# Routing of the sample tokens packed onto 128 partitions, two heads in each group of 32

### Which function is being tuned?

```python
PEER_HEADS, PEER_NKEYS, PEER_TOPK, PEER_QDIM = 8, 128, 16, 256

def peer_ffn(x, w_q, sub_keys, u, v):
    ...
    q = (xt @ w_q).reshape(n, PEER_HEADS, 2, PEER_QDIM // 2)
    s = jnp.einsum('nhcd,hckd->nhck', q, sub_keys).astype(jnp.float32)
    s1, i1 = lax.top_k(s[:, :, 0], PEER_TOPK)
    s2, i2 = lax.top_k(s[:, :, 1], PEER_TOPK)
    cand = (s1[..., :, None] + s2[..., None, :]).reshape(n, PEER_HEADS, PEER_TOPK * PEER_TOPK)
    cidx = (i1[..., :, None] * PEER_NKEYS + i2[..., None, :]).reshape(n, PEER_HEADS, PEER_TOPK * PEER_TOPK)
    top, sel = lax.top_k(cand, PEER_TOPK)
    eidx = jnp.take_along_axis(cidx, sel, axis=-1)
    gate = jax.nn.softmax(top, axis=-1)
    ...
        a = jax.nn.gelu(jnp.einsum('nhkd,nd->nhk', u[ek], xk).astype(jnp.float32), approximate=False)
        return jnp.einsum('nhk,nhkd->nd', (gk * a).astype(v.dtype), v[ek])
```

### What was edited?

For tile 2 the scores of half-head 4q+i go to partitions 32q to 32q+31 of one PSUM bank, so that each group of 32 partitions holds two heads (four half-heads). Every later operation of that routing works on 128 partitions and a quarter of the elements per partition, or a quarter of the instructions where there is one per half-head or head. The results then already lie where the expert slots want them, and eight small copies become two; the four copies of x to `xs` stay. The number of ticks and their weights follow the shorter list of work, spread over the same windows. Tiles 0 and 1 run as before.

```diff
     nc, step = k.nc, k.dve_steps
-    HC, r, v = 2 * PH, ROWS[t], k.nc.vector
+    packed = t == 2
+    H, r, v = (PH // 4 if packed else PH), 128, k.nc.vector
+    HC = 2 * H
     s = k.sbuf(name + "_s", [128, HC, NK], ctx=ctx)
...
-    PIECE = 4
-    SCORE_TICKS, COPY_TICKS = 4, 2
+    PIECE, TOP_PIECE = 4, min(4, H)
+    SCORE_TICKS, COPY_TICKS = (1, 1) if packed else (4, 2)
     weights = [0.3] * SCORE_TICKS + [0.3 if by_scalar else 1.0] * COPY_TICKS + [1.0, 1.0, 0.6] * (HC // PIECE) + [0.8]
-    weights += [1.0, 1.0, 0.6] * (PH // PIECE) + [0.8] + [1.1] * 6 + [0.3]
+    weights += [1.0 * TOP_PIECE / 4, 1.0 * TOP_PIECE / 4, 0.6 * TOP_PIECE / 4] * (H // TOP_PIECE) + [0.8] + [1.1 * H / PH] * 6 + [0.3]
...
     def copy_out(copy, b):
+        if packed:
+            return copy(s[:, 0:HC].rearrange("p a b -> p (a b)"), k.bank(bank0))
...
-        for i in range(HC):
+        for i, q in [(i, q) for i in range(HC) for q in range(4)] if packed else ():
+            last = nc.tensor.matmul(k.bank(bank0)[NS * q:NS * (q + 1), 128 * i:128 * (i + 1)], qT[:, HC * q + i, own or cols(t)],
+                                    keysT[:, HC * q + i, :], start=True, stop=True, skip_group_check=True)
+        if packed:
+            last.then_inc(scored, 1)
+            yield
+        for i in range(0 if packed else HC):
...
             for q in range(4):
-                some = slice(NS * q, NS * (q + 1))
-                v.tensor_copy(slots[some, 0:NS], ef[0:r, 0].rearrange("p h k -> p (h k)")[:, some])
-                v.tensor_copy(xs[some, :], k.x[0:NS, 2, :])
-                last = v.tensor_copy(gate[some, 0:NS], e[0:r].rearrange("p h k -> p (h k)")[:, some])
+                v.tensor_copy(xs[NS * q:NS * (q + 1), :], k.x[0:NS, 2, :])
+            v.tensor_copy(slots[:, 0:NS], ef[:, 0].rearrange("p h k -> p (h k)"))
+            last = v.tensor_copy(gate[:, 0:NS], e[:].rearrange("p h k -> p (h k)"))
```

More of the change, by code:

```diff
@@ L2237, in route @@
     atf = k.sbuf(name + "_atf", [128, HC, PK], ctx=ctx)
[L2238 to L2241, removed]
+    top = k.sbuf(name + "_top", [128, H, PK], ctx=ctx)
+    sel = k.sbuf(name + "_sel", [128, H, PK], U32, ctx)
+    half = k.sbuf(name + "_half", [128, 2, H, PK], U32, ctx)
+    halff = k.sbuf(name + "_halff", [128, 2, H, PK], ctx=ctx)
     ef = half.bitcast(F32)
-    e = k.sbuf(name + "_e", [128, PH, PK], ctx=ctx)
-    den = k.sbuf(name + "_den", [128, PH], ctx=ctx)
+    e = k.sbuf(name + "_e", [128, H, PK], ctx=ctx)
+    den = k.sbuf(name + "_den", [128, H], ctx=ctx)
     scored, copied, less, expd = [k.sem(name, n) for n in ("scored", "scores_out", "less_top", "expd")]
     flat = s[:, :, :].rearrange("p a n -> p (a n)")
-    pairs = flat[:, 0:PH * PAIRS].rearrange("p (h c) -> p h c", c=PAIRS)
+    pairs = flat[:, 0:H * PAIRS].rearrange("p (h c) -> p h c", c=PAIRS)
     same = flat.rearrange("p (h k j) -> p h k j", k=PK, j=PK)
     by_scalar = routed is not None
-    PIECE = 4
-    SCORE_TICKS, COPY_TICKS = 4, 2
+    PIECE, TOP_PIECE = 4, min(4, H)
+    SCORE_TICKS, COPY_TICKS = (1, 1) if packed else (4, 2)
     weights = [0.3] * SCORE_TICKS + [0.3 if by_scalar else 1.0] * COPY_TICKS + [1.0, 1.0, 0.6] * (HC // PIECE) + [0.8]
-    weights += [1.0, 1.0, 0.6] * (PH // PIECE) + [0.8] + [1.1] * 6 + [0.3]
+    weights += [1.0 * TOP_PIECE / 4, 1.0 * TOP_PIECE / 4, 0.6 * TOP_PIECE / 4] * (H // TOP_PIECE) + [0.8] + [1.1 * H / PH] * 6 + [0.3]
     EXP_TICK = len(weights) - 1
@@ L2300, in _, with sixteen_best @@
             yield
-        def sixteen_best(x, best, where, n, ready=None):
-            for i0 in range(0, n, PIECE):
+        def sixteen_best(x, best, where, n, size, ready=None):
+            for i0 in range(0, n, size):
                 if ready is not None and i0 % 8 == 0:
                     dve.wait_ge(ready, i0 // 8 + 1)
-                some = range(i0, i0 + PIECE)
+                some = range(i0, i0 + size)
                 for i in some:
@@ L2325, in sixteen_best @@
                 yield
-        yield from sixteen_best(s, val, at, HC, copied if by_scalar else None)
+        yield from sixteen_best(s, val, at, HC, PIECE, copied if by_scalar else None)
         v.tensor_copy(atf[0:r], at[0:r])
         first, second = val[0:r, 0:HC:2, :], val[0:r, 1:HC:2, :]
-        v.tensor_tensor(pairs[0:r, :, 0:PK], first[:, :, 0:1].broadcast_to([r, PH, PK]), second, ALU.add)
+        v.tensor_tensor(pairs[0:r, :, 0:PK], first[:, :, 0:1].broadcast_to([r, H, PK]), second, ALU.add)
         step(v.tensor_tensor(pairs[0:r, :, PK:PAIRS].rearrange("p h (i j) -> p h i j", j=SHORT), bc(first[:, :, 1:PK], 3, SHORT),
@@ L2334, in _ @@
         yield
-        yield from sixteen_best(pairs, top, sel, PH)
+        yield from sixteen_best(pairs, top, sel, H, TOP_PIECE)
         v.tensor_scalar(half[0:r, 0], sel[0:r], 3, None, ALU.logical_shift_right)
@@ L2344, in _ @@
         yield
-        iota = bc(bc(k.c("iota16")[0:r, :], 1, PK), 1, PH)
+        iota = bc(bc(k.c("iota16")[0:r, :], 1, PK), 1, H)
         for c in range(2):
@@ L2355, in _ @@
         step(v.tensor_scalar(ef[0:r, 0], ef[0:r, 0], float(layer * EXPERTS), None, ALU.add))
-        v.tensor_tensor(e[0:r], top[0:r], top[0:r, :, 0:1].broadcast_to([r, PH, PK]), ALU.subtract).then_inc(less, 1)
+        v.tensor_tensor(e[0:r], top[0:r], top[0:r, :, 0:1].broadcast_to([r, H, PK]), ALU.subtract).then_inc(less, 1)
         yield
```

### What does the profiler show before the change?

One profiled execution on the slowest core, in us unless ns is written; L12 is line 12 of the kernel. 1 busy time (PEld: TensorE's weight loads), 2 busy tenths in 40 slices (PEclk: granted clock), 3 DMA queues, 4 the chain that ended last, 5 costly groups with the idle time before them and its releaser, 6 DMA issues. The chain is left out here.

```text
span 2287.0 us, 19808 instructions
## 1 busy us (share of the span) xinstructions
PE 1739.7 (76%) x6083; PEld 827.0 (36%) x6083; DVE 1455.6 (64%) x3286; ACT 557.6 (24%) x1743; POOL 726.8 (32%) x612
## 2 busy tenths in 40 slices
PE   7998577947787778777977796779774678757766
PEld 5565354722333222233432242334321445513221
DVE  1564623568877764686569755864894655658965
ACT  1011420022232231252122321422231222222321
POOL 0022000025545542343334432333442222324352
PEclk9985768979999999898989898889897777779888
DMA  6222017059999999999999999899999999899997
GB/s 223 94 85 69 1 41 218 1 203 421 422 414 421 414 410 411 416 407 404 419 421 414 388 415 411 315 369 421 421 361 393 363 338 348 343 420 390 372 408 294
DMA packets 151105, 748.78 MB, mean 327 GB/s; under 512 B 22060, under 2 KB 54712, under 8 KB 71000
## 3 DMA queue, kind: packets, MB, share of 16 engines
q0 software_dynamic: 84480, 608.21, 65.4%
q1 hardware_dynamic: 66520, 139.31, 16.7%
HBM read 741.87 MB, written 5.60 MB: 327 GB/s over the span
## 5 line engine op out<-in xcount | busy, mean ns | idle before, releaser
L2573 PE MATMUL ps<-uv,diag 128*128 128x512 f32 (+1 forms) x1880 | 995.8, 672 | 298.8 <-ACT diag L2549 219.3
L2463 POOL DMA_INDIRECT uv<-in_experts_dram,slots x576 | 694.5, 1206 | 1372.8 <-PE ps L2573 967.7
L2481 DVE CUSTOM_DVE_ANT_0 uv<-uv,x 128x1024 f32<-128x1024 f32 x512 | 623.1, 1225 | 313.7 <-DMA uv<-in_experts_dram,slots 271.1
L2573 PEld LDWEIGHTS ps<-uv,diag 128*128 128x128 f32 (+1 forms) x1880 | 357.8, 202 | 855.1 <-issue 499.7
L2527 ACT ACTIVATE gelu<-dot 128x2 f32<-128x2 f32 x288 | 58.5, 203 | 1096.7 <-DVE dot L2481 1096.5
L2549 ACT ACTIVATE diag<-const,wgt 128x128 f32<-128x128 f32 (+1 forms) x470 | 165.0, 387 | 9.4
L616 PE MATMUL ps<-stream,xT 128*128 128x512 f32 x320 | 149.4, 609 | 13.6 <-DMA stream<-in_odd_w_in_dram 13.3
L2536 ACT ACTIVATE wgt<-gate,gelu 128x1 f32<-128x1 f32 x576 | 138.0, 287 | 40.9 <-SPq L2676 18.9
L2495 DVE SCALAR_TENSOR_TENSOR acc<-uv,wgt,acc 128x1024 f32<-128x1024 f32 x101 | 129.4, 1281 | 1.5 <-ACT wgt L2536 1.5
L2481 DVE CUSTOM_DVE_ANT_0 uv<-uv,xs 128x1024 f32<-128x1024 f32 x64 | 78.0, 1225 | 78.5 <-DMA uv<-in_experts_dram,slots 77.1
L616 PEld LDWEIGHTS ps<-stream,xT 128*128 128x128 f32 x320 | 60.3, 193 | 99.0 <-issue 80.2
(11 more groups left out here) (419 smaller groups left out, 1704.3 us busy)
## 6 DMA issues: line engine op xcount, KB each, us to landing
stream<-in_odd_w_in_dram SPq DMA_DIRECT2D x36, 1024.0 KB, 14.7
stream<-in_peer_w_q_dram SPq DMA_DIRECT2D x24, 1024.0 KB, 9.9
stream<-in_cache_dil_kv_dram SPq DMA_DIRECT2D x64, 256.0 KB, 8.9
cache<-in_even_w_in_dram SPq DMA_DIRECT2D x12, 1024.0 KB, 6.9
stream<-in_odd_w_out_dram SPq DMA_DIRECT2D x12, 1024.0 KB, 19.8
uv<-in_experts_dram,slots POOLq DMA_INDIRECT x576, 11.6
uv<-in_peer_w_q_dram SPq DMA_DIRECT2D x8, 1024.0 KB, 12.5
cache<-in_cache_win_kv_dram SPq DMA_DIRECT2D x8, 256.0 KB
```

What stands on the lines that cost most here:

```text
L2463: self.k.nc.gpsimd.indirect_dma_start(out=self.uv[:, s % RING, :], out_offset=None, in_=self.table, in_offset=bass.IndirectOffsetOnAxis(ap ...
L2481: ins = nc.vector.tensor_tensor_reduce(self.uv[:, s % RING, 0:D], self.uv[:, s % RING, 0:D], x, 1.0, 0.0, ALU.mult, ALU.add, self.dot[:, g ...
L2573: last = nc.tensor.matmul(k.bank(c)[0:m, :], self.diag[:, s % RING, 0:m], self.uv[:, s % RING, D + 512 * c:D + 512 * (c + 1)], start=(j == ...
```

### What were the times without the change?

| what | before |
|---|---|
| time, median of 3 runs | 2293.94 us (2290.35 to 2299.93) |
| profiled execution: time, span | 2289.07 us, 2287.0 us |
| PE busy | 1739.7 us (76%) |
| DVE busy | 1455.6 us (64%) |
| POOL busy | 726.8 us (32%) |
| ACT busy | 557.6 us (24%) |
| gathers of expert rows (queue q0) | 608.21 MB, 65.4% of the DMA engines' span |
| mean granted clock | 0.86 |

### What was predicted before the run?

It took layer 0 as bound by saturated gathers and layer 1 by a full VectorE holding gathers back: 3.3 + 4.5 = 7.8 us lacking, some of it staying, so 6 us gained, 2288 us from 2294, range 2279 to 2297.

### What happened to the run time?

Change in run time: -0.63%.

The changed kernel took 2279.35 us (median of 5 runs, 2278.49 to 2285.97) against 2296.12 us (median of 5, 2290.35 to 2299.93; the three runs of the kernel before that gave 2293.94 us are among them). The ratio is 0.9937, with a 95% interval of 0.9915 to 0.9958: faster by 0.63%, some 14 us. Run again on another occasion it gave 0.9939 (0.9920 to 0.9958).

The account below looks back on a forecast made before the run.

Parts of the forecast that it names:

- the layer-0 stretch is held by the gathers: Beside the opening expert steps: DMA engines 97% busy, VectorE waits 35.5 us for rows; removing its work gains about nothing.
- the gain lies in the layer-1 stretch: About 2075 to 2165 us: VectorE hardly idle, 19.62 of 20 us; relieving it frees ring slots sooner, 6 us expected.
- The work removed: Layer-1 routing: of some 53 us of VectorE work, an estimated 39 us goes, with the four copies of x left.
- The pieces: VectorE routing operations: instructions or elements fall to a quarter; elementwise about 4.5 us each kind, half-head searches about 4.2.
- the gain is not the work removed: Layer-1 stretch: the 39 us removed is not the gain, because the gathers were held back only a little.
- 6 us forecast: Layer-1 stretch: gathers below 422 GB/s lack 3.3 and 4.5 us, together 7.8; some stays, so 6 us gain.
- the last dip: Last 20 us of the layer-1 stretch: gathers at 327 GB/s, lacking 4.5 us; some belongs to change of visit and stays.
- the one that it gave a chance of 0.22: Whole kernel: the outcome faster by over 0.5%, chance 0.22, against 0.72 for within and 0.06 for slower.
- the threshold: Layer-1 stretch, forecast for half the time back: VectorE 80 to 88% busy, gathers 415 to 422 GB/s, two thirds of gain kept.
- fewer, denser pieces of routing or matmuls on four partition groups: Rival: denser ticks or stacked score matmuls stall the expert steps, 2300 or 2306 us; given little, slower overall 0.06.
- The opposite error: Layer-1 stretch: held-back gathers cost the whole 10 us and something after, for 2280 us; called likelier than the stall.

### Why was the prediction right in direction and too small in size?

**The main cause.** What the traces show of the gain, some 7 of the 14 us, comes from VectorE's time beside the expert steps of layer 1, steps 498 to 533. There VectorE was busy 19.6 of every 20 us, alternating dot products of gathered rows with the searches of the routing. The ring slots were released late and held the gathers back: they ran at 366 and then 327 GB/s at the end of the stretch. With two heads in each group of 32 partitions the routing takes about 33.5 us less of VectorE, which is then busy 13 to 14 of 20 us, and the gathers run at 420 to 423 GB/s to the end. From the issue of the gather of step 496 to that of step 548 it took 153.8 us before and 146.6 us after. With the packing kept but VectorE's time filled up again with work on scratch tiles, the ratio to the time before was 0.9989 (0.9972 to 1.0005), the same steps took 152.4 us, and the gathers fell to 331 GB/s. So at least the greater part of the gain is VectorE's time, and not the packed matmuls, the single score copy or the place of the results; up to 6 us for those are within the interval.

**The prediction said that the layer-0 stretch is held by the gathers: right in what the traces show.** It said that beside the opening steps VectorE already waited 35.5 us for rows and that less work would only lengthen that wait. The wait grew to 64.7 us, while VectorE's work in 480 to 620 us fell from 104.21 to 78.02 us. With layer 0 alone packed the kernel took 0.9989 of the time before (0.9973 to 1.0005). That is 2.5 us and up to 6, so "about nothing" is neither refuted nor shown to the microsecond.

**It said that the gain lies in the layer-1 stretch: right for the part that can be placed.** With layer 1 alone packed the kernel took 0.9965 (0.9947 to 0.9983) of the time before, 8 us less.

**The work removed: 39 us estimated, 33.5 us less busy time measured.** Without the copies of x, the durations of the routing's instructions in the layer-1 stretch sum to 57.1 us before and 17.5 us after, 39.6 us less, as estimated. The engine's busy time fell by less, 67.1 us for two routings, because the records of instructions that follow each other overlap, and short ones most: before, all durations in 2071 to 2168 us sum to 108.5 us, and the engine was busy for 94.65 us; after, in 2071 to 2164 us, 70.1 and 63.34 us. A sum of durations overstates what an engine is relieved of.

The pieces behaved as assumed. The searches, at 286 ns each on 128 partitions against 273 on 32, fell to a quarter by their number. The elementwise operations fell from 2275 to 686 ns, which is 0.30 and not 0.25: 1589 ns less for 1536 elements per partition leaves about 156 ns at none, an estimate that counts the partitions as costing nothing. That they cost next to nothing is seen in the two times of the search. The Trainium skill, in "VectorE: DVE Perf Modes", section "Why `tensor_reduce` can't reduce along partition axis", says that each of the 128 partition lanes is an independent pipeline that streams along the free dimension. By that, too, work on 32 partitions leaves three quarters of the lanes idle, and the trace agrees (273 against 286 ns).

**It said that the gain is not the work removed: right.** Of 33.5 us taken off VectorE in layer 1, the steps 496 to 548 gave 7 us in the two traces compared. Most of the rest turned into waits for rows: none before in 2071 to 2165 us, 25.6 us after. With half of VectorE's time given back, it was 82 to 88% busy, the gathers still ran at 419 to 422 GB/s and those steps took 144.4 us: in the traces, what costs is the last part, where VectorE is full.

**The size: 6 us forecast, 14 us measured (10 to 20).** The prediction read the gain from the gathers' rate: in the last 25 and 20 us of the stretch they ran below 422 GB/s, which it counted as 7.8 us. It kept 6 of them, because it put a part of the last dip down to the change of visit, and gave the other layer nothing. That term was too small by one or two us. The last dip vanished altogether, 327 to 423 GB/s. Over all traces steps 496 to 548 took 153.3 us on average with full VectorE time in layer 1 (153.8, 153.6, 152.4) and 144.7 us with less (146.6, 142.4, 144.3, 145.6, and 144.4 with half): 8.6 us, of which the last steps, 548 to 575, gave about 1.8 us back (67.0 to 68.8 us on average). That nets 6.8 us in the traces, and the time with layer 1 alone packed, 8 us (4 to 12), fits it. The greater part of the miss is gain that the prediction had nowhere, outside the layer-1 stretch, and its place is not shown.

So the time of 2279.35 us lies only 0.35 us inside the range of 2279 to 2297, and the likeliest outcome by the prediction, a gain within half a per cent, did not come: 0.63% belongs to the one that it gave a chance of 0.22.

**What stays open.** The whole change measured 0.9937 and 0.9939, so 14 us, and 7 to 8 of them are placed. Layer 0 measured 2.5 us when packed alone, and some 6 us as the difference between the whole change and the kernel with VectorE's time given back in layer 0 alone (0.9965, 0.9950 to 0.9980). No trace shows such a gain: up to step 160 those with the layer-0 work cut took 436.1 to 437.0 us and those without 436.2 to 438.9. Up to step 496 two traces of the same changed kernel differ by 7 us (1551.3 and 1558.6 us), so a gain of a few us outside the layer-1 stretch could hide in them.

Part of the scatter goes with TensorE's granted clock. The experiments have 125 timed executions, and among those of one kernel on one occasion a mean granted clock higher by 0.001 goes with a time shorter by about 0.8 us (a straight line fitted through all; that the clock is the cause is not shown). The mean clocks of the kernels differ: 0.8633 before and 0.8653 with the whole change on one occasion, and there 0.8615 with all of VectorE's time given back and 0.8669 with half. Taken at equal clock by that line, the gains are, as an estimate and each within some 3 us, 11 us for the whole change, 7 with layer 1 alone packed, 7 with the time given back in layer 0, 6 with half of the time given back, 4 with all of it and 2 with layer 0 alone. So the clock does not account for the gain. By these numbers the two layers nearly add up to the whole; half the time keeps little more than half of the gain, so the times do not show the threshold that the traces show; and a few us may come from something other than VectorE's time. These runs do not settle it.

**The rivals named.** That fewer, denser pieces of routing or matmuls on four partition groups would stall the expert steps did not happen: steps 0 to 70 took 172.9 us against 174.8. The opposite error, with 2280 us, had the time that came, but not for its reason: it put the whole gain down to the held-back gathers and what follows them, and there the traces show 6.8 us.

### What carries over to other kernels?

Look for stretches in which an engine has no wait at all while the share of the engine over the whole span looks harmless (64% of VectorE's here): work taken off it there is worth time (8 us with layer 1 alone), and the same work taken off where it already waits for the transfers is worth little (2.5 us with layer 0 alone, not told from zero). The size for such a stretch can be estimated from the rate of the transfers in it against the rate that they reach elsewhere: the two dips counted 7.8 us here, and the stretch gave 7 to 8. Here a dip just behind the full stretch belonged to it, too. Small batches that use 32 of 128 partitions are worth stacking where, as here, an operation costs by the elements of one partition and by the instruction: 4 searches of 286 ns did the work of 16 of 273. And differences of a few us in 2290 need the granted clocks of the runs beside them.

### What did the runs show of the hardware?

A search for the indices of eight values in 128 elements took 273 ns on 32 partitions and 286 ns on 128, and a replace of eight values 264 and 276 ns: about 12 ns more for four times the partitions. In the layer-1 stretch from 2096 to 2161 us the gathers ran at 419 to 424 GB/s in the traces in which VectorE was busy 68 to 85% of it. In the three traces in which it was busy 98% they still ran at 420 in the first 20 us and fell to 353 to 378 in the last 25. So the ring of 8 slots rode out an engine that was busy five sixths of the time, and a full engine slowed the gathers only after a while.
